# Issuing most of the input projection inside the mixers' loop

## The chip, the cores and the metric

The kernel runs on the 8 cores of one Trainium2 chip. Every core takes one prompt of 2048 tokens and 16 of the 128 sample sequences; nothing is exchanged between cores. The time is that of the device, in microseconds, for the slowest core. Each core has a matrix engine (TensorE, PE in the rows), a vector engine (VectorE, DVE), a scalar engine for functions and copies (ScalarE, ACT), GpSimd (POOL) and a queue engine for transfers (SyncE, SP). They run side by side, and each works through its own instructions in the order in which the program issues them. They wait for each other by semaphores.

## The reference

```python
for l in range(2):
    proj = h @ w_in[l]                        # 1024 -> 3864 columns, split into 19 pieces
    # A, gated delta rule: short conv + silu on q, k, v, l2 norms, beta, log_alpha,
    #    per chunk of 64 rows: a triangular solve (I + M) u = rhs, outputs, new state
    # B, HGRN2:  q = silu(bq), k = (1 - lb) * sigmoid(-bf), g = log1p(-k), v = bi
    # C, GLA:    q = cq * 32**-0.5, k = ck, v = cv, g = log_sigmoid(clr @ wg + bg) / 16
    # D, RetNet: q = rope(dq), k = rope(dk) / 8, v = dv, g = fixed per head
    # B, C, D: the same linear recurrence with a diagonal gate, chunk by chunk
    o = concat(norm(o_A) * silu(ag), norm(o_B) * silu(bg), norm(o_C) * silu(cg), norm(o_D) * silu(dg))
    x = layer_norm(ALPHA * x + o @ w_out[l])
    x = layer_norm(ALPHA * x + (silu(x @ w_g[l]) * (x @ w_u[l])) @ w_d[l])
```

Each mixer has 4 heads of 64 and a state per head that goes from chunk to chunk. Sample sequences have 4 tokens and states of their own.

## The kernel before

A core walks over its tokens in 9 tiles of 256 columns (`for ti in range(NTILES)`); the last has 64 prompt tokens and 64 sample tokens, so 128 columns. In each tile it goes through both layers: 18 tile-layers, one after the other. Activations lie with features on partitions and tokens on the free axis. All weights are first converted to bf16 and laid out in slabs in memory by 116 transfers on the POOL queue; the tile-layers then read a slab at a time over the SP queue into 4 rotating buffers (`load_slab`).

A tile-layer has these stages:

1. **Projection.** A loop over 16 slabs (`SLABS`) of about 256 columns, each with two *pieces* of 128 output features (32 pieces: aq0, aq1, ..., dg1). For a piece, 8 matmuls accumulate into a PSUM bank of 512 words taken in turn from three (`bank("big")`, banks 0, 1, 2). What empties the bank depends on the piece. Gates (ag, bg, cg, dg) and bq take one silu on ScalarE. bf takes exp, a multiply-add, a reciprocal, a clamp and a log, on ScalarE and VectorE by turns. The values bi, cv, dv take two masked copies (`vb`, one on ScalarE, one on VectorE), then 4 matmuls with the constant `I2`, then a copy into `vpair`. dq and dk take a copy, a matmul with the constant `rot` and three VectorE operations. clr takes a copy, a matmul, exp and log.
2. **Mixers.** Two Python generators, `gen_A` (delta rule) and `gen_G` (B, then C, then D), are stepped by turns: one *round* is one step of `gen_A` up to its next `yield`, then one of `gen_G`. So the generators set the order in which every engine gets its instructions. In a prompt tile `gen_A` takes 72 rounds: rounds 0 to 5 are the six short convs (VectorE, then a silu); 6 to 10 the norms of q and k and the gates, in which a matmul, a log, an exp and a VectorE product follow each other four times; 11 prepares the first head pair (copies, an `I2` product); 12 to 15 are its four chunks (scores and gate rows, banks 0 to 3, small columns in the fifth bank); 16 and 17 the decay masks; 18 to 27 the inversion of the triangular matrices by five squarings (matmuls, ScalarE copies, VectorE sums); 28 a transpose. Rounds 29 to 46 do the same for the second head pair, and 47 to 70 are the recurrence over the four chunks, in which each step needs the one before. `gen_G` has 18 steps for each of B, C and D: per head pair a cumulative sum with exponentials, two steps of masked products, one of scores and transposes; then the state and output matmuls. It ends in round 54.
3. **Norm and gate** of the outputs, another `I2` product per head pair, the output projection, layer norm, the feed-forward network, layer norm.

The helper `Tracker` records which instruction last wrote and read each *named* tile and makes an instruction wait for it; slices of a tile share its name. All matmuls stand at line 135, transposes at L139, ScalarE functions at L152, ScalarE and VectorE copies at L175 and L176, VectorE products and sums at L155, L164, L165, L171 and reciprocals at L186. The two places that the change touches most are the loop `for (c0, c1, chs) in SLABS` and the driver `_gens = [gen_A(), gen_G()]`.

## Time and profile before

| | us |
|---|---|
| time, median of 2 runs | 8571.95 (8553.91 to 8589.98) |
| the profiled execution's own time | 8490.89 |
| its span on the slowest core (core 3) | 8489.9 |
| span of the fastest core (core 4) | 8452.0 |
| TensorE busy on core 3 | 5378.6 |
| VectorE busy | 2973.4 |
| ScalarE busy | 1849.6 |

Core 3 is read everywhere below. Busy times are sums over the whole program and say little by themselves, because the stages follow each other and have different limits. A prompt tile-layer starts its projection at 3871.69 us; its mixers' first VectorE operation starts at 3932.87 us, and its output projection at 4176.90 us. In a row of a timeline the first number is the start, the second the duration of the merged instructions, and the square bracket tells how long the engine had been idle before and what it waited for.

### The profile page before, as it was taken

The page shows a single profiled execution, that of the slowest core. Times are in us where ns is not written, and L with a number is a line of the kernel's source. Part 1 is how long each engine was busy: PE and PEld are TensorE (multiplying, and loading weights), DVE is VectorE, ACT ScalarE, POOL GpSimd, SP SyncE. Part 2 cuts the span into 40 slices and gives each one's busy share as a digit, 9 for nine tenths or more (in the row PEclk, how much of TensorE's full clock was granted, in tenths as well). Part 3 has the DMA queues.
Part 4 walks back from the last instruction along what each step waited for, and adds up shares of the span by engine and source line. Part 5 has one row for each costly group of instructions (what it writes and reads, how often), then busy time and mean ns, then how long its engine had stood idle before and what let it go on. Part 6 is the DMA issues. An engine that isn't in the chain of part 4 may idle for free.

```text
span 8489.9 us, 109071 instructions; the slowest of 8 cores (8452.0 to 8489.9 us)
## 1 busy us (share of the span) xinstructions
PE 5378.6 (63%) x31440; PEld 4466.1 (53%) x31440; DVE 2973.4 (35%) x7493; ACT 1849.6 (22%) x4212; POOL 104.6 (1%) x120
## 2 busy tenths in 40 slices
PE   4757666665767676765666666757666566655454
PEld 3636556564646465654656465646555465643433
DVE  2414333333333242433333332434333333334243
ACT  2112131213131221213121212222121312121111
POOL 1110000000000000000000000000000000000000
PEclk7676766767586766676666767676767667675656
DMA  9992211213040303121120303031212103031403
GB/s 134 105 169 37 84 57 58 72 36 106 1 130 1 119 23 95 35 82 59 39 91 18 124 1 125 6 102 39 91 39 82 59 17 113 11 122 26 138 24 108
DMA packets 351701, 589.31 MB, mean 69 GB/s; under 512 B 128546, under 2 KB 212918, under 8 KB 351116
## 3 DMA queue, kind: packets, MB, share of 16 engines
q1 hardware_dynamic: 218188, 527.70, 19.7%
q0 software_dynamic: 132928, 54.63, 7.6%
q8 instruction: 266, 4.36, 0.2%
q14 instruction: 319, 2.61, 0.1%
HBM read 620.12 MB, written 71.39 MB: 81 GB/s over the span
## 4 chain that ended last, share of the span: by engine, by line
PE 54%; DVE 18%; DMA 10%; ACT 9%; issue 8%; DVEq 1%; ACTq 0%; SPq 0%
PE ps L135 53%; DMA sb_slab<-wslab 7%; DVE sb_fm L155 4%; ACT sb_fm L152 2%; DVE sb_bdt L164 2%; ACT L152 2%; PE ps L139 1%; ACT sb_bdt L152 1%; DMA sb_o_all<-xp 1%; DVE sb_fm L171 1%; ACT sb_xT L152 1%; ACT sb_x1T L152 1%; DVE sb_bdt L155 1%; DVE sb_oT L171 1%; DVEq L61 1%
## 5 line engine op out<-in xcount | busy, mean ns | idle before, releaser
L135 PE MATMUL ps<-sb_x1Tb,sb_slab 128*128 128x256 bf16 (+1 forms) x6336 | 765.1, 284 | 420.4 <-ACT sb_x1Tb L152 292.2
L135 PE MATMUL ps<-sb_c,sb_bdt 128*128 128x64 f32 x2176 | 464.6, 383 | 848.6 <-DVE sb_bdt L164 668.2
L135 PEld LDWEIGHTS ps<-sb_x1Tb,sb_slab 128*128 128x128 bf16 x6336 | 618.8, 104 | 568.7 <-issue 473.2
L135 PEld LDWEIGHTS ps<-sb_c,sb_bdt 128*128 128x128 f32 x2176 | 422.9, 288 | 923.2 <-issue 923.2
L135 PE MATMUL ps<-sb_xTb,sb_slab 128*128 128x256 bf16 (+3 forms) x4608 | 634.0, 302 | 252.5 <-ACT sb_xTb L152 201.7
L135 PEld LDWEIGHTS ps<-sb_xTb,sb_slab 128*128 128x128 bf16 (+1 forms) x4608 | 485.4, 112 | 382.8 <-issue 284.7
L135 PE MATMUL ps<-sb_bdt 128*128 128x128 f32 x3808 | 570.6, 310 | 64.2 <-ACT sb_bdt L175 56.0
L135 PEld LDWEIGHTS ps<-sb_bdt 128*128 128x128 f32 x3808 | 531.1, 222 | 100.3 <-issue 96.5
L175 ACT COPY sb_bdt<-ps 128x512 f32<-128x512 f32 (+1 forms) x405 | 218.2, 539 | 1621.3 <-PE ps L135 1594.6
L135 PE MATMUL ps<-sb_fm,sb_c 128*128 128x256 f32 (+1 forms) x1008 | 288.3, 423 | 359.9 <-DVE sb_fm L155 165.3
L155 DVE TENSOR_TENSOR sb_fm<-ps,sb_fm 128x256 bf16<-128x256 f32 (+1 forms) x396 | 162.3, 410 | 765.0 <-PE ps L135 756.9
L135 PE MATMUL ps<-sb_fm,sb_slab 128*128 128x256 bf16 (+1 forms) x3168 | 371.9, 277 | 87.9 <-DMA sb_slab<-wslab 81.1
L152 ACT ACTIVATE sb_fm<-ps 128x256 f32<-128x256 f32 (+1 forms) x666 | 240.5, 371 | 818.0 <-PE ps L135 791.6
L135 PEld LDWEIGHTS ps<-sb_fm,sb_c 128*128 128x128 f32 x1008 | 191.8, 211 | 424.0 <-issue 406.6
L135 PEld LDWEIGHTS ps<-sb_fm,sb_slab 128*128 128x128 bf16 x3168 | 300.8, 102 | 156.4 <-issue 117.4
L152 ACT ACT_TABLE_LOAD x217 | 278.4, 1283 | 267.0 <-PE ps L135 128.0
L135 PE MATMUL ps<-sb_c,sb_rowx 4*128 4x1 f32 (+1 forms) x1088 | 266.2, 353 | 88.0 <-DVE sb_rowx L155 88.0
L152 ACT ACTIVATE sb_fm<-sb_fm 128x256 f32<-128x256 f32 (+1 forms) x576 | 213.5, 400 | 425.7 <-DVE sb_fm L164 116.7
L135 PEld LDWEIGHTS ps<-sb_c,sb_rowx 4*128 4x128 f32 x1088 | 250.5, 314 | 104.3 <-issue 98.7
L155 DVE TENSOR_TENSOR sb_bdt<-ps,sb_bdt 128x512 f32<-128x512 f32 (+2 forms) x225 | 137.1, 609 | 344.5 <-PE ps L135 343.6
L135 PE MATMUL ps<-sb_bdqG,sb_bdt 128*128 128x128 f32 x816 | 145.2, 333 | 115.6 <-DVE sb_bdt L171 115.6
L171 DVE SCALAR_TENSOR_TENSOR sb_o_all<-ps,sb_colsb,sb_sm 128x64 f32<-128x64 f32 x132 | 37.5, 284 | 505.5 <-PE ps L135 505.5
(227 smaller groups left out, 8117.8 us busy)
## 6 DMA issues: line engine op xcount, KB each, us to landing
sb_slab<-wslab SPq DMA_DIRECT2D x720, 512.0 KB, 4.5
sb_slab<-wslab SPq DMA_DIRECT2D x288, 352.0 KB, 4.0
wslab<-w_in POOLq DMA_DIRECT2D x28, 512.0 KB, 64.4
wslab<-w_g POOLq DMA_DIRECT2D x22, 512.0 KB, 105.9
wslab<-w_u POOLq DMA_DIRECT2D x22, 512.0 KB, 106.6
wslab<-w_d POOLq DMA_DIRECT2D x32, 352.0 KB, 57.3
sb_o_all<-xp SPq DMA_DIRECT2D x15, 512.0 KB, 3.8
y_p<-sb_o_all SPq DMA_DIRECT2D x15, 512.0 KB, 2.7
```

What stands on the lines that cost most here:

```text
L61: self.eng[e].wait_ge(sem, val)
L135: return self.op("pe", lambda e: e.matmul(out, lhsT, rhs, start=start, stop=stop), [lhsT, rhs], [out])
L139: return self.op("pe", lambda e: e.transpose(out, in_, ident), [in_, ident], [out])
L152: return self.op("act", lambda e: e.activation(out, in_, func, **kw), rd, [out])
L155: return self.op(eng, lambda e: e.tensor_tensor(out, in0, in1, op), [in0, in1], [out])
L164: return self.op(eng, lambda e: e.tensor_scalar(out, in0, s1, None, op0), rd, [out])
L171: return self.op("dve", lambda e: e.scalar_tensor_tensor(out, in0, scalar, in1, op0, op1), rd, [out])
L175: return self.op(eng, lambda e: e.copy(out, in_), [in_], [out])
```

## The change

The projection code becomes a generator `stageA(slab_list, inter)` with a `yield` after each piece. The first 4 slabs (8 pieces: aq, ak, av, aba, ag0) are still issued in one go with the banks and buffers of before. The other 12 slabs (24 pieces) become a third generator, `stageS`, that is stepped first in each round, so one piece is issued in each of rounds 0 to 23. `gen_G` does nothing until the slabs of its mixer are issued (`sprog`): B from round 8 on, so that it ends about 8 rounds later than before.

Inside the rounds the pieces have one PSUM bank (bank 4) for everything: the projection, the `I2` product, the `rot` product and that of clr. Their temporaries are slices of `x1T` (8 slices, one name), and `vb` the two halves of `oT` (one name). Bank 4 is taken from `gen_A`, which uses bank 7 and bank 3 in its place and takes the banks of its `I2` product from 0, 1 and 2.

```diff
-        rr = {"big": [0, (0, 1, 2)], "prep": [0, (3, 4)], "G": [0, (5, 6)]}
+        rr = {"big": [0, (0, 1, 2)], "prep": [0, (3, 4)], "G": [0, (5, 6)], "S4": [0, (4,)]}
+        def tmpS():
+            t_ = x1T[:, tmps_i[0], :]
+            tmps_i[0] = (tmps_i[0] + 1) % 8
+            return t_
+        def next_vbS():
+            v_ = oT[:].bitcast(F32).rearrange("p (a c) t -> p a c t", a=2)[:, vbs_i[0], :, :]
+            vbs_i[0] = (vbs_i[0] + 1) % 2
+            return v_
-                for (c0, c1, chs) in SLABS:
-                    w = c1 - c0
-                    sv = load_slab("in", l, c0, 8, w)
-                    for (name, cc, cw) in chs:
-                        b = bank("big")
...
+                def stageA(slab_list, inter):
+                    bk = (lambda: bank("S4")) if inter else (lambda: bank("big"))
+                    tm = tmpS if inter else tmp
+                    vbf = next_vbS if inter else next_bdt
+                    for (c0, c1, chs) in slab_list:
+                        w = c1 - c0
+                        sv = load_slab("in", l, c0, 8, w)
+                        for (name, cc, cw) in chs:
+                            b = bk()
+                            for kc in range(8):
+                                T.matmul(b[0:cw, 0:nt], sv[:, kc, cc - c0:cc - c0 + cw], xTb[:, kc, 0:nt],
+                                         start=(kc == 0), stop=(kc == 7))
...
+                            elif kind == "bf":
+                                e = tm()
+                                T.act(e[:, 0:nt], ps, AF.Exp)
+                                rl = rlb[:, 2 * l + idx: 2 * l + idx + 1]
+                                T.ts(e[:, 0:nt], e[:, 0:nt], rl, ALU.mult, rl, ALU.add)
+                                kk_ = qk[("B", "k")][idx]
+                                T.recip(kk_[:, 0:nt], e[:, 0:nt])
...
+                                pb = bk()
+                                for c in range(nch):
+                                    T.matmul(pb[:, c * 64:(c + 1) * 64], vb[:, c, :], I2)
...
+                            yield
-                        pb = bank("prep")
+                        pb = bank("big")
-                        P1, P2, P3, P4, P5 = banks[0], banks[1], banks[2], banks[3], banks[4]
+                        P1, P2, P3, P4, P5 = banks[0], banks[1], banks[2], banks[3], banks[7]
-                            Q1, Q2, Q3 = (banks[2], banks[3], banks[4]) if j % 2 else (banks[0], banks[1], banks[4])
+                            Q1, Q2, Q3 = (banks[2], banks[3], banks[7]) if j % 2 else (banks[0], banks[1], banks[7])
-                            BD = banks[7] if pr == 0 else banks[4]
+                            BD = banks[7] if pr == 0 else banks[3]
                     for m in ("B", "C", "D"):
                         mi = MIX.index(m)
+                        while sprog[0] < {"B": 8, "C": 12, "D": 16}[m]:
+                            yield
-                _gens = [gen_A(), gen_G()]
+                for _ in stageA(SLABS[0:4], False):
+                    pass
+                sprog = [4]
+
+                def stageS():
+                    for k_ in range(4, 16):
+                        for _ in stageA(SLABS[k_:k_ + 1], True):
+                            yield
+                        sprog[0] = k_ + 1
+                _gens = [stageS(), gen_A(), gen_G()]
```

How the change moves instructions is shown at three places of the first tile-layer (the others are alike).

VectorE, from the last operation of the first four slabs (the copy into `sb_ba`) on. Before, the projection's own operations follow (`sb_rlb`: bf; `sb_bdt<-ps,sb_c`: the second masked copy of a value piece):

```order
L176 COPY sb_ba<-ps 8x256
L165 TENSOR_SCALAR sb_fm<-sb_fm,sb_rlb 128x256
L186 RECIPROCAL sb_fm<-sb_fm 128x256
L165 TENSOR_SCALAR sb_fm<-sb_fm 128x256
L165 TENSOR_SCALAR sb_fm<-sb_fm,sb_rlb 128x256
L186 RECIPROCAL sb_fm<-sb_fm 128x256
L165 TENSOR_SCALAR sb_fm<-sb_fm 128x256
L164 TENSOR_SCALAR sb_bdt<-ps,sb_c 128x4x64 x2
```

Now the convs come first, and the operations of bf stand between two of them:

```order
L164 TENSOR_SCALAR sb_fm<-sb_fm,sb_pp 128x256
L171 SCALAR_TENSOR_TENSOR sb_fm<-sb_fm,sb_pp 128x256 x3
L165 TENSOR_SCALAR sb_x1T<-sb_x1T,sb_rlb 128x256
L186 RECIPROCAL sb_fm<-sb_x1T 128x256
L165 TENSOR_SCALAR sb_x1T<-sb_fm 128x256
L176 COPY sb_hist<-sb_fm 128x3
L164 TENSOR_SCALAR sb_fm<-sb_fm,sb_pp 128x256
L171 SCALAR_TENSOR_TENSOR sb_fm<-sb_fm,sb_pp 128x256 x3
```

The convs no longer stand behind the whole projection; the fourth and fifth now stand behind a bf piece each.

TensorE, rounds 11 and 12 (`sb_oT`: the value pieces' `I2` product; `sb_bdt 128x64`: that of `gen_A`; `sb_bdqG` and L139: the scores and transposes of `gen_G`; `sb_rowx` and so on: a chunk of `gen_A`). Now:

```order
L135 MATMUL ps<-sb_c,sb_oT 128x64 x4
L135 MATMUL ps<-sb_c,sb_bdt 128x64 x4
L135 MATMUL ps<-sb_bdqG,sb_bdt 128x128 x4
L139 MATMUL ps<-sb_c,sb_bdt 128x128 x4
L135 MATMUL ps<-sb_xTb,sb_slab 128x256 x8
L135 MATMUL ps<-sb_c,sb_oT 128x64 x4
L135 MATMUL ps<-sb_c,sb_rowx 128x1 x3
```

Before, the chunk followed the `I2` product of `gen_A` directly. Now a score step of `gen_G` and a whole value piece, with its inner `I2` product, stand between them.

TensorE, rounds 16 to 19 (`sb_x1T,sb_c`: the `rot` product of dq and dk; `sb_bdt 128x128`: the inversion). Now:

```order
L135 MATMUL ps<-sb_xTb,sb_slab 128x256 x8
L135 MATMUL ps<-sb_x1T,sb_c 128x256
L139 MATMUL ps<-sb_c,sb_bdt 128x128 x4
L135 MATMUL ps<-sb_bdt 128x128 x8
L135 MATMUL ps<-sb_xTb,sb_slab 128x256 x8
L135 MATMUL ps<-sb_x1T,sb_c 128x256
L135 MATMUL ps<-sb_bdt 128x128 x4
```

Before, the transposes and the products of the inversion had no projection between them. Now a dk piece, with a `rot` product that waits for its copy, stands ahead of the inversion's third product.

## Rows read from the trace of the kernel before

**Rows 1.** The page's first line, busy times, granted clock and DMA in 40 slices.

```profile
span 8489.9 us, 109071 instructions; the slowest of 8 cores (8452.0 to 8489.9 us)
...
PE 5378.6 (63%) x31440; PEld 4466.1 (53%) x31440; DVE 2973.4 (35%) x7493; ACT 1849.6 (22%) x4212; POOL 104.6 (1%) x120
...
PEclk7676766767586766676666767676767667675656
DMA  9992211213040303121120303031212103031403
```

**Rows 2.** Windows of core 3, busy times of each engine by stretch.

```profile
core 3: us, PE busy (x) PEld busy (x) DVE busy (x) ACT busy (x) POOL busy (x), PEclk, DMA share, GB/s
3871.69:3932.87 61.18, 42.17 (x290) 32.45 (x290) 14.39 (x28) 20.05 (x41) 0.00 (x0) 0.84 0.36 118
3932.87:3953.80 20.93, 5.72 (x36) 4.94 (x36) 18.02 (x50) 10.82 (x21) 0.00 (x0) 0.63 0.15 50
3953.80:3983.36 29.56, 9.87 (x31) 6.77 (x31) 13.02 (x33) 9.37 (x22) 0.00 (x0) 0.50 0.00 0
3983.36:4010.65 27.29, 26.03 (x105) 23.17 (x105) 4.27 (x11) 1.55 (x4) 0.00 (x0) 0.50 0.00 1
4010.65:4014.12 3.47, 3.47 (x18) 3.47 (x17) 3.36 (x7) 0.00 (x0) 0.00 (x0) 0.50 0.00 0
4014.12:4037.46 23.34, 21.79 (x161) 20.58 (x162) 11.89 (x27) 10.13 (x22) 0.00 (x0) 0.86 0.01 1
4093.41:4136.83 43.42, 28.20 (x122) 24.61 (x120) 10.23 (x41) 4.04 (x18) 0.00 (x0) 0.56 0.00 1
1100.10:1405.00 304.90, 202.96 (x1101) 176.37 (x1102) 118.24 (x285) 67.44 (x154) 0.00 (x0) 0.65 0.09 27
7560.70:7912.80 352.10, 177.08 (x731) 114.00 (x732) 146.12 (x376) 53.21 (x161) 0.00 (x0) 0.58 0.17 46
```

**Rows 3.** Timeline of TensorE, projection stage: start, us, what, idle before.

```profile
3871.69 11.70 PE L135 MATMUL ps<-sb_xTb,sb_slab 128*128 128x256 bf16 x80 [10.76 <-ACT sb_xTb L152]
3883.55 3.65 PE L135 MATMUL ps<-sb_xTb,sb_slab 128*128 128x256 bf16 x32 [0.16 <-ACT sb_fm L152]
3895.15 1.94 PE L135 MATMUL ps<-sb_c,sb_bdt 128*128 128x64 f32 x8 [7.95 <-DVE sb_bdt L164]
3896.88 1.92 PE L135 MATMUL ps<-sb_xTb,sb_slab 128*128 128x256 bf16 x8
...
3908.92 1.08 PE L135 MATMUL ps<-sb_c,sb_bdt 128*128 128x64 f32 x8 [1.31 <-DVE sb_bdt L164]
...
3920.40 0.67 PE L135 MATMUL ps<-sb_fm,sb_c 128*128 128x256 f32 x2 [1.71 <-ACT sb_fm L175]
```

**Rows 4.** Timeline of VectorE, the same tile-layer.

```profile
3880.77 0.41 DVE L176 COPY sb_ba<-ps 8x256 f32<-8x256 f32 x1 [10.73 <-PE ps L135]
...
3887.83 1.75 DVE L186 RECIPROCAL sb_fm<-sb_fm 128x256 f32<-128x256 f32 x1
...
3932.87 0.34 DVE L164 TENSOR_SCALAR sb_fm<-sb_fm,sb_pp 128x256 f32<-128x256 f32 x1
3933.33 1.67 DVE L171 SCALAR_TENSOR_TENSOR sb_fm<-sb_fm,sb_pp 128x256 f32<-128x256 f32 x3
```

**Rows 5.** Timeline of ScalarE: a masked copy, and the first norm.

```profile
3928.64 0.47 ACT L152 ACTIVATE sb_bdt<-ps,sb_c 128x256 f32<-128x256 f32 x1 [1.78 <-PE ps L135]
...
3956.32 1.28 ACT L152 ACT_TABLE_LOAD   x1 [1.94 <-DVE sb_fm L164]
3957.61 0.92 ACT L152 ACTIVATE sb_fm<-sb_fm 128x256 f32<-128x256 f32 x2
```

**Rows 6.** Timeline of TensorE, a norm matmul and a score product of the diagonal mixers.

```profile
3954.44 1.19 PE L135 MATMUL ps<-sb_fm,sb_c 128*128 128x256 f32 x2 [8.33 <-ACT sb_fm L152]
...
3960.64 1.92 PE L135 MATMUL ps<-sb_bdqG,sb_bdt 128*128 128x128 f32 x8
```

**Rows 7.** Timeline of TensorE in the delta recurrence over chunks.

```profile
4118.67 0.66 PE L135 MATMUL ps<-sb_sm,sb_TT 128*128 128x64 f32 x2 [0.90 <-DVE sb_sm L164]
```

More of the change, by code:

```diff
@@ L474, in tmp @@
             return t_
-        tmpg_i, tmpd_i = [0], [0]
+        tmpg_i, tmpd_i, tmps_i, vbs_i = [0], [0], [0], [0]
+        def tmpS():
[6 more added lines that the diff above has]
+            return v_
         def tmpG():
@@ L714, in build_program @@
-                if dbg == "proj" and l == 0 and ti in (0, 8):
-                    o_ = 0 if ti == 0 else 2048
-                    T.dma(dbg_d[:, o_ + 0:o_ + nt], qk[("B", "q")][0][:, 0:nt])
-                    T.dma(dbg_d[:, o_ + 256:o_ + 256 + nt], qk[("B", "k")][1][:, 0:nt])
-                    T.dma(dbg_d[:, o_ + 512:o_ + 512 + nt], qk[("B", "g")][1][:, 0:nt])
-                    T.dma(dbg_d[:, o_ + 768:o_ + 768 + nt], qk[("C", "g")][0][:, 0:nt])
-                    T.dma(dbg_d[:, o_ + 1024:o_ + 1024 + nt], qk[("D", "q")][1][:, 0:nt])
-                    T.dma(dbg_d[:, o_ + 1280:o_ + 1280 + nt], qk[("D", "k")][0][:, 0:nt])
-                    T.dma(dbg_d[:, o_ + 1536:o_ + 1536 + 256], vpair[("B", 1)][:].rearrange("p c v -> p (c v)"))
-                    T.dma(dbg_d[:, o_ + 1792:o_ + 1792 + nt], xT[:, 3, 0:nt])
@@ L852, in gen_A @@
                             T.act(vbd[:, 0:nch, sl], v3(cs[4 + pr]), AF.Copy, scale=rmc)
-                        pb = bank("prep")
+                        pb = bank("big")
                         for c in range(nch):
@@ L1081, in build_program @@
                             _gens.remove(g_)
+                if dbg == "proj" and l == 0 and ti in (0, 8):
+                    o_ = 0 if ti == 0 else 2048
+                    T.dma(dbg_d[:, o_ + 0:o_ + nt], qk[("B", "q")][0][:, 0:nt])
+                    T.dma(dbg_d[:, o_ + 256:o_ + 256 + nt], qk[("B", "k")][1][:, 0:nt])
+                    T.dma(dbg_d[:, o_ + 512:o_ + 512 + nt], qk[("B", "g")][1][:, 0:nt])
+                    T.dma(dbg_d[:, o_ + 768:o_ + 768 + nt], qk[("C", "g")][0][:, 0:nt])
+                    T.dma(dbg_d[:, o_ + 1024:o_ + 1024 + nt], qk[("D", "q")][1][:, 0:nt])
+                    T.dma(dbg_d[:, o_ + 1280:o_ + 1280 + nt], qk[("D", "k")][0][:, 0:nt])
+                    T.dma(dbg_d[:, o_ + 1536:o_ + 1536 + 256], vpair[("B", 1)][:].rearrange("p c v -> p (c v)"))
+                    T.dma(dbg_d[:, o_ + 1792:o_ + 1792 + nt], xT[:, 3, 0:nt])
                 oa = o_all[:, 0:nch, :, :]
```

124 lines of the change are left out of this document (56 added, 68 removed).

## The prediction

> **What bounds the kernel now.** I read the page first: the span, the busy shares and the granted clock [rows 1]. No engine is full; TensorE, the busiest, works 63% of the span, and its clock moves between its levels all the time. So the limit is looked for stage by stage, in windows of one tile-layer [rows 2]. The projection up to the first conv takes 61.2 us, with TensorE busy for 42.2 of them at a clock of 0.84. The mixers then fall into stretches with different limits. Convs (20.9 us): VectorE is busy for 18.0. Norms and gates (29.6 us): nobody is full, it is a chain from engine to engine. Chunks of the first head pair (27.3 us): TensorE is busy for 26.0, at a clock of 0.50. Decay (3.5 us) and inversion (23.3 us): TensorE again, now at 0.86. The last stretch, the recurrence (43.4 us), is a chain once more: TensorE waits 0.90 us for VectorE before a step of 0.66 us [rows 7]. Another prompt tile-layer gives the same total for projection and mixers, 304.9 us against 64.3 + 241 here; the last tile's takes 352.1 us [rows 2]. Within the projection, the timeline of TensorE [rows 3] shows where it stands still: 7.95 us for the two bf pieces, 1.31 us inside each value piece, 0.7 to 1.7 us inside clr, dq and dk.
>
> **What the change removes.** The convs need only the first four slabs. VectorE's last operation of these, the copy into `sb_ba`, starts at 3880.77 and lasts 0.41 [rows 4], so the first conv can start 3881.2 - 3871.7 = 9.5 us after the projection starts, not 61.2 us after it. That is **-51.7 us** per prompt tile-layer. Against it stand 24 pieces that must be paid in rounds 0 to 23. Loads cost nothing: the mixers use no DMA to speak of (share 0.00 in rows 2), and the order on the SP queue stays; the 4 buffers come free later but are wanted later too.
>
> **What it adds**, stretch by stretch, each against its own row of rows 2. A piece of 8 matmuls takes 3.65 / 4 = 0.91 us at the high clock and 1.92 us at the low one, an `I2` product 1.08 or 1.94, a `rot` product 0.67 or 1.19, a function or copy on ScalarE 0.4 to 0.5 [rows 3, 5, 6]. About 0.1 us goes by at each hand-over.
>
> *Convs, rounds 0 to 5.* One conv is 0.34 + 1.67 us plus a short copy, 2.3 us, and `gen_G`'s work is gone, so six take 13.8 us. Rounds 3 and 4 have a bf piece: its exp stands on ScalarE behind the silu of the conv before it, and these two functions need a table load between them, of 1.28 us, that starts only when the wait is over [rows 5]. Then VectorE does bf's 0.4 + 1.75 + 0.3 us ahead of the next conv (the reciprocal by its row, the two short ones by a conv's first operation, rows 4). Silu, load, exp, bf, then conv: 0.5 + 1.28 + 0.4 + 0.1 + 2.6 + 2.3 = 7.2 us; in round 4 a load for the silu comes on top, 8.4; in round 5 that load, the silu and a value piece, 5.2. Together 3 x 2.3 + 7.2 + 8.4 + 5.2 = 27.7 us: **+6.8**.
>
> *Norms and gates, rounds 6 to 11.* Before, a round with a table load took 1.4 (a matmul of 1.19 and the hand-over) + 2.8 (load 1.28, log and exp 0.92, VectorE 0.4) + 1.0 (the product and the square) = 5.2 us [rows 5, 6]. Now the piece stands first in both queues: its matmuls, 1.92, must end before its silu, and the log stands behind that silu. Round 6 has a value piece with its `I2` product: 5.5 us. Round 7: 5.2 + 1.92 - 0.4 + 0.2 = 6.9. Round 8: one more load, 8.3. Round 9: 5.6, behind `gen_G`'s exponentials. Rounds 10 and 11: 14.1 for the gate chain as before, and 3.9 because ScalarE holds cv0's copy into `vpair` (which waits for an `I2` product) ahead of `gen_A`'s masked copies. Sum 44.3 us against 29.6: **+14.8**.
>
> *Chunks, rounds 12 to 15.* TensorE is full, so all counts: 4 pieces x 1.92 = 7.7, the `I2` product 1.9, the one of clr 0.7, the waits inside cv1 and clr 1.3 + 0.9, and 2.6 because the chunk's rows (`sb_rowx`) stand on VectorE behind clr's last operation. Sum **+15.0**; `gen_G` brings as much as it did.
>
> *Decay, rounds 16 and 17, up to the transposes.* Now 3.5 us, because VectorE's mask operations follow each other. With dq0, dq1 and dk0 ahead of them, VectorE first waits for a piece (1.92), a copy (0.5), a `rot` product (1.3) and does three operations (1.3, by 0.4 to 0.5 each), partly behind each other since the slices of `x1T` share a name. I count 5.0 + 2.7 + 2.8 + 5.0 = 15.5 us: **+12.0**.
>
> *Inversion, rounds 18 to 23.* At the high clock: dk1 2.5 us, dv0 and dv1 2.7 and 3.0 (piece 0.91, `I2` 1.08, the rest waiting), dg0 1.6 (a table load ahead of the inversion's copy), dg1 1.0: **+10.8**.
>
> *The 8 rounds by which `gen_G` is late.* D's second half falls into the recurrence: two score steps of 1.92 us for the products alone [rows 6], a cumulative sum with its exponentials, masked products, all in a chain that has idle time but no room in its order. Less is left for the second head pair's chunks, 3 or 4 us. I take **+8.0**; the ends are 0 (all in idle time) and 14.
>
> *Clock.* Where a score step and a piece stand together, over 3.8 us without a wait between them, TensorE's clock may rise for a moment: **-2.5**. The row speaks for little more: through the whole chunk stretch, with TensorE busy for 26.0 of 27.3 us, the granted clock was 0.50, that is 1.2 GHz [rows 2]. The Trainium skill ("TensorE: Matmul & The Clock Gate", Part 1) has it that the slow level is the default and that sustained activity releases it; by that rule denser rounds could run at 2.4 GHz, which is the second rival below.
>
> Sum per prompt tile-layer: -51.7 + 6.8 + 14.8 + 15.0 + 12.0 + 10.8 + 8.0 - 2.5 = **+13.2 us**. There are 16 of them. The very first I count at nothing, because the weights' conversion sets its end (DMA at 99% in the first slices, rows 1). In the last tile the pieces have 128 columns and the projection is shorter; I put +2 us on each of its two. 15 x 13.2 + 4 = 202 us on 8490.9, the profiled execution's own time: 8693. The median of the runs, 8571.95, is 1.0095 times that execution, so I forecast 8693 x 1.0095 = **8775 us**, 2.4% slower. A measurement of this kernel tells about 2% from no change, that is 8400 to 8743.
>
> **The rivals.**
>
> *Overlap works (24%).* The chain waits of the convs, norms and decay hide their pieces, and only TensorE's own time counts: 2 + 5 + 10.3 + 4 + 9 + 4 = 34.3 against 51.7, so -17.4 us. For it: TensorE has 15 idle us in the convs and 20 in the norms [rows 2]. Against it: the pieces don't only need TensorE, they stand in the queues of ScalarE and VectorE ahead of the chain. 8490.9 - 15 x 17.4 - 16 = 8214, times 1.0095: 8292 us.
>
> *The chunks run at the high clock (20%).* In the projection, which is made of these pieces, the clock was 0.84 in spite of gaps of 1.31 us. If it holds from round 11 to 17, the 42 us of the chunk stretch shrink by 12, so that +1.2 us are left: 8513, or 8595 us, no change.
>
> *One bank is the bound (12%).* A piece can't start before the last reader of bank 4, and each such wait stops TensorE for all three generators. If the inner waits double, from about 15 us to 30, +28 us: 8915, or 9000 us.
>
> **How the numbers follow.** The forecast has 44%; its own range is 8620 to 8930, from `gen_G`'s late work at 0 or 14 and the other waits at a few us to both sides; 8 of the 44 fall within 2%. The range over all cases is 8320 to 9020: it reaches nearly to the first rival's value and takes in the third. Faster by over 2%: 22% (20 from the overlap, 2 from the clock). Within 2%: 30% (8, 18 from the clock, 4 from the overlap). Slower: 48% (36 + 12).
>
> **What the changed profile would show.** The first conv some 10 us after the projection's start, whatever comes after. In the windows by round: about 28, 44, 42, 16 and 34 us where 21, 30, 27, 3.5 and 23 stand now; if norms and decay keep their 30 and 3.5, the overlap rival is right. 12 table loads a tile-layer in place of 10 in these two stages, by my count of the functions in the new order. The granted clock in the chunks: 0.5 or so for the forecast, near 1 for the second rival. Waits of TensorE before bank 4's pieces for a ScalarE copy, short in the forecast, and over 1 us each in the third. I would be wrong above all in taking the ScalarE and VectorE queues as chains that nothing fills: if they are ahead of TensorE at the start of a round, half of these terms vanish.

## The result and the profile after

The changed kernel takes 8770.87 us (median of 11 runs, 8746.90 to 8796.52), the kernel before, on the same chip, 8552.93 (10 runs). The ratio is **1.0288, 95% interval 1.0256 to 1.0320**: 2.9% slower. It is taken over the runs in which neither half of the chip fell behind at a lower granted clock, which is why it is not the 1.0255 of these two medians. The forecast was 8775 us, or 1.024 by ratio. That the two times lie only 4 us apart is partly luck; the part on the prediction shows where.

The profiled execution took 8758.13 us, 267 more than that of before. Its page, for [rows 1]:

```profile
span 8757.1 us, 108983 instructions; the slowest of 8 cores (8733.1 to 8757.1 us)
...
PE 5488.6 (63%) x31440; PEld 4474.3 (51%) x31440; DVE 2972.8 (34%) x7493; ACT 1892.0 (22%) x4252; POOL 104.6 (1%) x120
...
PEclk7666767766676767675676767676767667675656
DMA  9991211212030303121030303031211203031313
```

No engine is fuller than it was. TensorE does the same 31440 matmuls in 110 us more, since more of their time falls at the low clock (mean granted clock of the core 0.686, before 0.693); the rest is waiting.

The windows of core 1, in the tile-layer that stands where that of [rows 2] stood. They run from the projection's start to the first conv, then over convs, norms and gates, chunks, decay, inversion; the last one is the recurrence:

```profile
core 1: us, PE busy (x) PEld busy (x) DVE busy (x) ACT busy (x) POOL busy (x), PEclk, DMA share, GB/s
4004.57:4013.80 9.23, 9.22 (x61) 6.92 (x62) 0.34 (x1) 2.24 (x6) 0.00 (x0) 0.73 0.36 115
4013.80:4041.08 27.28, 9.73 (x61) 6.82 (x59) 16.13 (x37) 11.78 (x19) 0.00 (x0) 0.67 0.28 89
4041.08:4082.90 41.82, 18.89 (x76) 11.86 (x75) 14.89 (x37) 15.33 (x34) 0.00 (x0) 0.54 0.11 38
4082.90:4122.27 39.37, 34.89 (x147) 28.30 (x148) 9.34 (x19) 5.87 (x13) 0.00 (x0) 0.54 0.09 27
4122.27:4138.77 16.50, 10.02 (x39) 6.40 (x38) 8.07 (x20) 3.59 (x7) 0.00 (x0) 0.60 0.10 32
4138.77:4178.38 39.61, 31.14 (x219) 28.01 (x219) 11.52 (x28) 14.31 (x29) 0.00 (x0) 0.86 0.13 41
...
4236.06:4291.70 55.64, 37.23 (x152) 33.67 (x152) 18.20 (x61) 6.24 (x24) 0.00 (x0) 0.55 0.00 1
```

The first conv starts 9.2 us after the projection, not 61.2. All of this, and more, is paid again by the later stretches: 27.3, 41.8, 39.4, 16.5 and 39.6 us where 20.9, 29.6, 27.3, 3.5 and 23.3 stood, and 55.6 for the recurrence's 43.4.

**How a round looks.** TensorE of the changed kernel, convs and norms (start, us, what, idle before):

```profile
4031.48 1.87 PE L135 MATMUL ps<-sb_xTb,sb_slab 128*128 128x256 bf16 x8 [7.24 <-ACT sb_x1T L152]
4039.20 1.94 PE L135 MATMUL ps<-sb_c,sb_oT 128*128 128x64 f32 x8 [5.86 <-DVE sb_hist L176]
...
4046.77 1.17 PE L135 MATMUL ps<-sb_fm,sb_c 128*128 128x256 f32 x2
4047.73 1.92 PE L135 MATMUL ps<-sb_xTb,sb_slab 128*128 128x256 bf16 x8
4053.38 1.19 PE L135 MATMUL ps<-sb_fm,sb_c 128*128 128x256 f32 x2 [3.73 <-DVE sb_fm L155]
4054.36 1.91 PE L135 MATMUL ps<-sb_xTb,sb_slab 128*128 128x256 bf16 x8
4061.29 1.19 PE L135 MATMUL ps<-sb_fm,sb_c 128*128 128x256 f32 x2 [5.01 <-DVE sb_fm L179]
```

ScalarE over the same rounds:

```profile
4049.74 0.38 ACT L152 ACTIVATE sb_fm<-ps 128x256 f32<-128x256 f32 x1 [2.30 <-PE ps L135]
4050.14 1.28 ACT L152 ACT_TABLE_LOAD   x1
4051.43 0.92 ACT L152 ACTIVATE sb_fm<-sb_fm 128x256 f32<-128x256 f32 x2
4056.36 1.28 ACT L152 ACT_TABLE_LOAD   x1 [4.00 <-PE ps L135]
4057.65 0.38 ACT L152 ACTIVATE sb_fm<-ps 128x256 f32<-128x256 f32 x1
4058.05 1.28 ACT L152 ACT_TABLE_LOAD   x1
4059.35 0.92 ACT L152 ACTIVATE sb_fm<-sb_fm 128x256 f32<-128x256 f32 x2
```

And VectorE:

```profile
4054.75 0.42 DVE L164 TENSOR_SCALAR sb_fm<-ps 128x256 f32<-128x256 f32 x1 [1.52 <-PE ps L135]
4060.38 0.42 DVE L171 SCALAR_TENSOR_TENSOR sb_fm<-sb_fm 128x256 f32<-128x256 f32 x1 [5.21 <-ACT sb_fm L152]
```

Follow the round from 4053.38 to 4061.29, 7.9 us. TensorE does the norm's matmul (`sb_fm,sb_c`), then the piece (1.91). ScalarE has waited 4.00 us for the piece, because its silu stands ahead of the norm's log; a load, the silu, a load back, and only at 4059.35 log and exp, though VectorE had their input ready at 4055.2. TensorE meanwhile stands idle for 5.01 us. Its idle time did not hide the piece: part of it was made by the piece. Before, a round with one load took 5.2 us [rows 5, 6].

**All tile-layers.** One tile-layer tells little of a mean, so the next table gives the mean of tile-layers 1 to 15 (counted from 0) on the slowest core of each profiled run, in us between the starts of named operations in the trace: the projection's first matmul, the first and the sixth conv, the first copy into `sb_vpA`, the first write of `sb_att`, the two writes of `sb_TT`, the first reduction into `sb_nstat`, and the output projection; at the end the table loads in it.

| kernel | to 1st conv | convs | norms, gates | chunks, decay | rest, inversion | 2nd head pair | recurrence | to output | sum | loads |
|---|---|---|---|---|---|---|---|---|---|---|
| before | 63.1 | 17.7 | 34.2 | 26.3 | 25.0 | 57.4 | 44.9 | 39.4 | 308.0 | 10 |
| the change | 8.8 | 25.4 | 46.6 | 48.4 | 41.3 | 59.1 | 56.0 | 39.3 | 324.8 | 12 |
| e1 | 62.0 | 10.7 | 30.1 | 26.8 | 25.9 | 58.5 | 55.5 | 39.4 | 308.8 | 6 |
| e2 | 9.2 | 24.8 | 45.9 | 48.9 | 41.9 | 58.7 | 55.6 | 39.3 | 324.3 | 12 |
| e3 | 9.0 | 25.2 | 43.5 | 37.8 | 33.4 | 76.3 | 58.7 | 39.3 | 323.1 | 14 |
| e4 | 41.9 | 29.9 | 57.1 | 27.6 | 24.9 | 56.4 | 45.4 | 39.4 | 322.6 | 12 |
| e5 | 18.0 | 62.3 | 38.0 | 26.9 | 25.7 | 60.2 | 47.0 | 39.4 | 317.3 | 8 |
| e8 | 9.2 | 21.9 | 43.4 | 47.6 | 46.7 | 58.0 | 56.1 | 39.4 | 322.3 | 14 |
| e11 | 20.5 | 10.6 | 48.7 | 57.3 | 29.1 | 58.6 | 55.8 | 39.4 | 320.0 | 4 |
| e6 | 56.7 | 17.3 | 34.1 | 26.3 | 24.5 | 58.5 | 44.5 | 40.7 | 302.6 | 10 |
| e7 | 20.5 | 63.9 | 34.8 | 26.3 | 30.0 | 64.9 | 48.2 | 40.6 | 329.0 | 8 |
| e9 | 9.4 | 10.8 | 83.7 | 26.3 | 26.3 | 61.8 | 51.8 | 39.4 | 309.4 | 2 |
| e10 | 9.1 | 10.9 | 79.6 | 26.1 | 26.9 | 61.9 | 51.2 | 40.6 | 306.4 | 4 |
| e12 | 9.0 | 10.9 | 92.0 | 23.1 | 25.4 | 52.3 | 43.6 | 40.6 | 296.9 | 4 |

The change costs 16.85 us in each of these 15, so 253. The other three tile-layers bring 23: the first takes 331 instead of 313 us, the last two 356 and 353 instead of 352 and 352. That makes 276; the span grew by 267, so some 9 us come back between the tile-layers. (The profiled execution of e9 took 8608.58 us, 100 more than that kernel's median, so its row is too long: on core 1 of the same execution the sum is 306.6. In e9 to e12 the sixth conv starts before the projection is over; "norms, gates" then holds the rest of the projection.)

### The profile page after: what moved, and what is told of

Read it like the earlier page. It is cut to its first block, busy times and chain, and to the rows that moved or that the text cites. A ratio compares the mean times of both kernels' runs of the same rounds, so it can differ in the third digit from the quotient of the medians.

```text
span 8757.1 us, 108983 instructions; the slowest of 8 cores (8733.1 to 8757.1 us)
## 1 busy us (share of the span) xinstructions
PE 5488.6 (63%) x31440; PEld 4474.3 (51%) x31440; DVE 2972.8 (34%) x7493; ACT 1892.0 (22%) x4252; POOL 104.6 (1%) x120
## 4 chain that ended last, share of the span: by engine, by line
PE 52%; DVE 18%; DMA 10%; ACT 9%; issue 9%; DVEq 1%; ACTq 0%; SPq 0%
PE ps L135 51%; DMA sb_slab<-wslab 7%; DVE sb_fm L155 4%; ACT L152 2%; PE ps L139 2%; ACT sb_fm L152 2%; ACT sb_x1T L152 1%; DVE sb_bdt L164 1%; DVE sb_bdt L155 1%; DMA sb_o_all<-xp 1%; DVE sb_fm L171 1%; ACT sb_xT L152 1%; DVE sb_oT L171 1%; ACT sb_bdt L152 1%; DVEq L61 1%
## 5 line engine op out<-in xcount | busy, mean ns | idle before, releaser
L135 PE MATMUL ps<-sb_xTb,sb_slab 128*128 128x256 bf16 (+3 forms) x4608 | 791.9, 339 | 471.8 <-ACT sb_xTb L152 202.1
L135 PEld LDWEIGHTS ps<-sb_xTb,sb_slab 128*128 128x128 bf16 (+1 forms) x4608 | 522.5, 122 | 711.4 <-issue 573.5
L135 PE MATMUL ps<-sb_c,sb_bdt 128*128 128x64 f32 x1360 | 319.4, 412 | 498.0 <-DVE sb_bdt L164 414.0
L135 PEld LDWEIGHTS ps<-sb_c,sb_bdt 128*128 128x128 f32 x1360 | 291.4, 315 | 530.6 <-issue 530.6
L152 ACT ACTIVATE sb_fm<-ps 128x256 f32<-128x256 f32 (+1 forms) x594 | 219.3, 372 | 898.2 <-PE ps L135 895.5
L135 PE MATMUL ps<-sb_c,sb_oT 128*128 128x64 f32 x816 | 157.8, 355 | 346.0 <-DVE sb_kTbd L164 138.2
L135 PE MATMUL ps<-sb_fm,sb_c 128*128 128x256 f32 (+1 forms) x864 | 232.6, 414 | 197.0 <-DVE sb_fm L155 107.7
L135 PEld LDWEIGHTS ps<-sb_c,sb_oT 128*128 128x128 f32 x816 | 143.0, 263 | 382.8 <-issue 382.8
L135 PEld LDWEIGHTS ps<-sb_fm,sb_c 128*128 128x128 f32 x864 | 166.9, 210 | 236.6 <-issue 220.1
L155 DVE TENSOR_TENSOR sb_attG<-ps,sb_c 128x512 f32<-128x512 f32 (+1 forms) x120 | 73.4, 612 | 608.6 <-PE ps L135 595.7
```

Source lines behind the costliest of these rows:

```text
L135: return self.op("pe", lambda e: e.matmul(out, lhsT, rhs, start=start, stop=stop), [lhsT, rhs], [out])
L152: return self.op("act", lambda e: e.activation(out, in_, func, **kw), rd, [out])
L155: return self.op(eng, lambda e: e.tensor_tensor(out, in0, in1, op), [in0, in1], [out])
```

## The experiments

Each ratio is to the kernel before, run on the same chip in the same session, with its 95% interval in brackets.

### Where the cost sits: e1 to e3

**e1** is the kernel before, with `gen_G` told to wait 8 rounds, as it does in the change:

```
 def gen_G():
+    for _ in range(8):
+        yield
```

> The kernel before, with nothing changed but that gen_G (mixers B, C, D) starts in round 8 instead of round 0, as it does in the change. If the late gen_G is a cost of its own (queue theory): the second half of the mixers, from the second head pair on, grows by 9 to 13 us a prompt tile-layer, and the six convs shrink by about 6 us because VectorE is theirs alone; net +5 us, ratio to before 1.005 to 1.015. If the late gen_G only fills idle time (overlap rival): the convs' gain alone is left, ratio 0.985 to 0.99.

Ratio 1.0049 [1.0009, 1.0089], at the lower edge of what I gave. The late end costs 11.7 us (second head pair and recurrence, 114.0 against 102.3) and gives back 11.2 in convs and norms. In windows of the recurrence, before and e1:

```profile
3610.40:3655.31 44.91, 29.48 (x123) 25.85 (x121) 10.83 (x44) 4.14 (x18) 0.00 (x0) 0.54 0.00 1
```

```profile
3600.53:3655.73 55.20, 35.61 (x156) 32.13 (x153) 19.41 (x65) 6.13 (x24) 0.00 (x0) 0.59 0.00 1
```

Of the 33 extra matmuls 32 are `gen_G`'s. So a late `gen_G` alone is worth 0.8 us a tile-layer. And e1 is the right thing to hold the change against, for in both `gen_G` is equally late: the change saves 53.2 us in the projection for 24 pieces, **2.22 each**, and pays 14.7 (convs, 6 pieces) + 16.5 (norms, gates, 6) + 37.1 (up to the inversion's end, 12) = 68.3, **2.84 each**: 2.5, 2.7 and 3.1 by stage. These 15 us, plus 1.0 later, are the 16.0 between the sums.

**The clock's part in it.** Up to the inversion's end both kernels do the same 595 matmuls. The windows of this whole stretch, in the tile-layer of the windows above, e1 (core 1) and then the change (core 1), columns as before:

```profile
3871.94:4026.08 154.14, 97.18 (x595) 80.10 (x596) 57.95 (x134) 44.31 (x100) 0.00 (x0) 0.73 0.17 54
4004.57:4175.69 171.12, 113.56 (x595) 88.18 (x596) 57.60 (x133) 50.56 (x101) 0.00 (x0) 0.65 0.15 49
```

The change takes 17.0 us more; TensorE is busy for 16.4 us more, at a granted clock of 0.65 instead of 0.73, and idle for 57.6 us instead of 57.0. So none of the idle time was filled, and nearly the whole loss against e1 stands in the same matmuls taking longer. In the mean of the 15 tile-layers it is 13.4 of 15.1 us, and the eight matmuls of a piece alone take 1.53 us in the change and 1.09 in e1. The longer matmuls and the queues can't be told apart by this, since a chain without overlap also has to wait for every slower matmul; no run held the clock fixed.

**e2** gives the pieces of the first rounds three banks in place of one:

```
-"S4": [0, (4,)]
+"S4": [0, (4,)], "S3": [0, (3, 4, 7)]     # S3 for pieces of rounds 0 to 10
```

> The changed kernel, with banks 3, 4 and 7 by turns for the pieces of rounds 0 to 10, where gen_A does not use 3 and 7, and bank 4 alone from round 11 on. Queue theory: the pieces already run ahead of what empties them, ratio to before 1.024 to 1.030, against 1.029 for the change (under 4 us a tile-layer gained). One-bank rival: convs and norms lose half of their +20 us, ratio 1.00 to 1.01.

1.0299 [1.0221, 1.0378], as expected; no stage moved by over 0.7 us. The rival of the one bank falls, for the rounds in which it was tried. For the later rounds the trace of the change has the price: from `sb_vpA` to the inversion's end TensorE waits 1.8 us a tile-layer ahead of the projection matmuls of all 12 pieces together, at most four times.

**e3** cuts a piece in two at its inner product, so that TensorE's queue holds other work while the copy is made:

```
 (after vb is written; after lrT; after raw)
+if inter:
+    yield
 ...T.matmul of I2, wgc, rot
```

> The changed kernel, with one more yield inside each value, dq, dk and clr piece, between the copy and the matmul that needs it, so that gen_A's and gen_G's instructions stand between the two; the pieces then take 35 rounds in place of 24, and B starts 2 rounds later. If the waits inside the pieces are paid in full (about 12 us a tile-layer by their gaps) and nothing else: ratio 0.99 to 1.00. Queue theory, in which the ends of the pieces still stand ahead of the chain on ScalarE and VectorE and B gets later: 1.015 to 1.025. If the waits inside the pieces cost nothing: 1.03 or more.

1.0269 [1.0201, 1.0337], a little above what I gave: chunks 10.7 us shorter, inversion 7.9; but there are more rounds with a piece now, and they reach into the second head pair, +17.2, and the recurrence, +2.7. The cost moved with the work.

### Is it TensorE's idle time that hides a piece: e4, e8, e5

**e4** leaves only the last 12 pieces in the rounds, those of rounds 0 to 11, where TensorE is idle most, and none in the full chunks:

```
-for _ in stageA(SLABS[0:4], False):
+for _ in stageA(SLABS[0:10], False):
...
-for k_ in range(4, 16):
+for k_ in range(10, 16):
```

> The changed kernel, with slabs 0 to 9 (20 pieces, both bf among them) issued ahead of the rounds and only the last 12 pieces inside, in rounds 0 to 11, where TensorE has idle time; gen_G starts in round 0 again, and the chunks and the inversion hold no pieces. Queue theory: the first conv starts some 22 us earlier than before; convs and norms grow by 6 to 8 and 10 to 13 us; ratio to before 0.99 to 1.005. Overlap rival (idle TensorE hides pieces): convs and norms grow by under 5 us together, ratio 0.96 to 0.97. If pieces cost the same wherever they stand: half of the change's loss, 1.014.

1.0252 [1.0190, 1.0315]. **My expectation failed**, and so did the 1.014 for pieces that cost the same everywhere. Chunks, inversion and recurrence are back within 1.3 us of before, as they should be; but convs (+12.2) and norms and gates (+22.8) take 35.0 us more for 12 pieces, 2.9 each, where the projection gave back 21.2, 1.8 each. Idle TensorE hides nothing there. The clock has a part in this too: the eight matmuls of these pieces take 1.65 us each here, 1.11 in the projection of before.

**e8** adds to e2 a yield between a piece's matmuls and what empties the bank, so that ScalarE never waits for matmuls issued in the same round; the piece generator takes two steps a round, so that it is still one piece:

```
 T.matmul(...)   # 8 of them
+if inter:
+    yield
 ps = b[0:cw, 0:nt]
```

> The kernel e2 (the change with banks 3, 4 and 7 in rounds 0 to 10), with one more yield in each piece between its 8 matmuls and what empties their bank: in each round the piece of the round before is emptied, which needs no wait, and then the matmuls of this round's piece are issued. Queue theory (ScalarE and VectorE stand at the head of each round waiting for the piece's own matmuls, 1.9 us at the low clock, while the chain's log and exp stand behind): norms and gates shrink by 8 to 10 us a tile-layer against e2, the chunks by up to 2; ratio to before 0.995 to 1.008. If the piece costs because TensorE, VectorE or ScalarE have the work to do at all, wherever its order: under 2 us, ratio 1.024 to 1.030.

1.0279 [1.0225, 1.0333]: failed as well. The ratio came out as I had given for the other case, in which a piece costs because the engines have its work to do at all. ScalarE, rounds of the norms:

```profile
4021.12 0.37 ACT L175 COPY sb_vpB<-ps 128x256 f32<-128x256 f32 x1 [2.88 <-PE ps L135]
4021.51 1.28 ACT L152 ACT_TABLE_LOAD   x1
4022.80 0.93 ACT L152 ACTIVATE sb_fm<-sb_fm 128x256 f32<-128x256 f32 x2
4023.75 1.28 ACT L152 ACT_TABLE_LOAD   x1
4025.04 0.39 ACT L152 ACTIVATE sb_fm<-ps 128x256 f32<-128x256 f32 x1
4026.62 1.28 ACT L152 ACT_TABLE_LOAD   x1 [1.19 <-DVE sb_fm L164]
```

The silu has its matmuls ready and waits no more, but the loads on both sides of it stay in the chain, and so does the value piece's copy, which waits 2.88 us for its inner product. Convs gained 2.9 us against e2, norms and gates 2.5, and the inversion lost 4.8. That the wait taken out uncovered the next one is my reading of these rows; no run shows it by itself.

**e5** puts four pieces in a round, on banks 3, 4 and 7, so that all 24 are gone before the norms:

```
+for _ in range(4):        # in each round
+    next(s_)
```

> The changed kernel, with four pieces a round in place of one, so that all 24 pieces are issued in rounds 0 to 5, beside the convs alone, with banks 3, 4 and 7 by turns; gen_G starts in round 2. Queue theory (a conv is VectorE work that a stream of pieces can hide, since the pieces are then the longer chain): projection and convs together take 60 to 68 us where they took 81 before, norms, chunks and inversion are as before; ratio 0.955 to 0.975. If convs and pieces only add up (9 + 54 + 11 to 18): ratio 0.99 to 1.00.

1.0225 [1.0162, 1.0288], failed. Projection and convs take 80.3 us together, before 80.8, and in e1, without `gen_G` beside the convs, 72.7: convs and pieces did not overlap at all. TensorE:

```profile
3979.69 1.94 PE L135 MATMUL ps<-sb_c,sb_oT 128*128 128x64 f32 x8 [12.81 <-DVE sb_oT L164]
```

The wait behind the bf pieces is 12.81 us where it was 7.95 [rows 3]: VectorE's share of each piece now stands behind a conv of 2 us, whatever is ready.

### What a piece brings into the queues: e11, e6, e7, e9

**e11** is the change with its pieces in another order: bf and clr (which need VectorE and exp) go ahead of the rounds, the convs get the six silu pieces, norms and chunks those that only copy, the four silu pieces of cg and dg come last. The slabs in short, with `|` where the rounds begin:

```
-aq ak av aba+ag0 | ag1+bq0 bq1+bf0 bf1+bi0 bi1+bg0 bg1+cq ck+cv0 cv1+clr cg dq dk dv dg
+aq ak av aba bf clr | ag bq bg bi cq+ck cv dq dk dv cg dg
```

> The changed kernel with its slabs recut and put in another order, 22 pieces in the rounds instead of 24: bf0, bf1 and clr (exp, ln, reciprocal) go ahead with the first seven; rounds 0 to 5 (convolutions) get the six silu pieces ag, bq, bg; then the pieces that only copy (bi, cq, ck, cv, dq, dk, dv) beside norms, chunks and decay; the four silu pieces cg, dg last. Theory (contents of the queues): the convolutions fall from 25 to 15-19 us, the norms and gates from 46.5 to 38-43, table loads from 12 to 8 or 9, the projection grows from 9 to 16-18: net -4 to -10 us a tile-layer against the change, ratio to the kernel before 1.000 to 1.018. Rival (number of pieces alone counts): only the two pieces fewer count, the stages together lose at most 2 us, ratio 1.024 to 1.03.

1.0210 [1.0121, 1.0298], between what I gave for the theory and for the rival; the interval reaches into both. Its parts tell more than its sum. **Convs: 10.6 us with six pieces beside them, against 10.7 in e1 with none.** A conv is VectorE work, and these pieces don't touch VectorE; here the overlap is complete, though the pieces' matmuls ran mostly at the low clock (1.61 us for eight). Table loads fell from 12 to 4. But norms and gates did not get shorter, 48.7 us, nor chunks and decay, 57.3. TensorE, the four norm matmuls and a value piece, and ScalarE's one load among them:

```profile
3561.08 0.77 PE L135 MATMUL ps<-sb_fm,sb_c 128*128 128x256 f32 x2
...
3564.54 1.26 PE L135 MATMUL ps<-sb_c,sb_oT 128*128 128x64 f32 x8 [1.47 <-DVE sb_oT L164]
3569.52 1.19 PE L135 MATMUL ps<-sb_fm,sb_c 128*128 128x256 f32 x2 [3.72 <-DVE sb_fm L155]
...
3574.73 0.78 PE L135 MATMUL ps<-sb_fm,sb_c 128*128 128x256 f32 x2 [2.31 <-DVE sb_fm L179]
...
3579.52 1.19 PE L135 MATMUL ps<-sb_fm,sb_c 128*128 128x256 f32 x2 [2.89 <-DVE sb_fm L155]
```

```profile
3566.28 1.28 ACT L152 ACT_TABLE_LOAD   x1
```

Here the sum of the stage hides what a load costs, because e11 put value pieces where the silu pieces had been. The three rounds between norm matmuls, mean of the 15 tile-layers, in us:

| kernel | 1st round | 2nd | 3rd |
|---|---|---|---|
| e1, no pieces | 5.3, 1 load | 4.0, no load | 4.1, no load |
| the change | 6.6, silu piece, 1 load | 7.9, silu piece, 2 loads | 5.2, cq, no load |
| e11 | 9.6, value piece, 1 load | 5.2, cq, no load | 5.5, ck, no load |

So a piece with one function or copy costs 1.1 to 1.4 us in such a round, the two loads that a silu brings with it come to 2.7 more (7.9 against 5.2), and a value piece costs 4.3, through its matmuls, its masked copies on ScalarE and VectorE and its second product.

**e6** is the kernel before with its eight gate pieces (matmuls and one silu) moved into the recurrence, one in three rounds, behind the steps of `gen_A` and `gen_G`:

```
+def gates():
+    while not arec[0]:        # set when gen_A reaches the recurrence
+        yield
+    ... a piece of ag, bg, cg, dg; then three yields
+_gens = [gen_A(), gen_G(), gates()]
```

> The kernel before, with the slabs cut so that the eight gate pieces (ag, bg, cg, dg: 8 matmuls and one silu) have slabs of their own, and these issued one in three rounds in the recurrence, after gen_A's and gen_G's steps, where TensorE waits 1.9 us in each 4.75. Everything else stays in the projection. Overlap as such: the projection gets 8 to 11 us shorter, the recurrence 0 to 4 us longer; ratio 0.98 to 0.99. If a piece in the rounds costs 2.6 to 3.2 us there as it does in the chunks: +10 to +14 against -10, ratio 1.00 to 1.01.

**0.9928 [0.9890, 0.9966]**: 0.7% faster than before, between what I gave for the two cases. TensorE in the recurrence of e6:

```profile
3571.81 0.53 PE L135 MATMUL ps<-sb_sm,sb_TT 128*128 128x64 f32 x2
...
3575.31 1.91 PE L135 MATMUL ps<-sb_xTb,sb_slab 128*128 128x256 bf16 x8
3577.01 0.53 PE L135 MATMUL ps<-sb_sm,sb_TT 128*128 128x64 f32 x2
```

A step takes 5.20 us with the piece in it. Before, from this row to that of [rows 7], it took 4.74, with a wait of 0.90 at that place:

```profile
4113.93 0.66 PE L135 MATMUL ps<-sb_sm,sb_TT 128*128 128x64 f32 x2 [0.90 <-DVE sb_sm L164]
```

The piece of 1.91 costs 0.46 here, and the stage as a whole nothing (44.5 us against 44.9). In this tile-layer part of that is the clock: the first half of the stretch, where `gen_G` still works, was granted 0.73, before 0.58. The projection got only 6.4 us shorter, 0.8 a piece, and 1.3 us come back in the stage behind the recurrence.

**e7** is e6 and e5 together.

> The edits of e5 and e6 together: 17 pieces in rounds 0 to 4 beside the convs, the eight gate pieces in the recurrence. If the two gains add: ratio 0.94 to 0.965. If the shorter projection no longer hides the convs: no better than e5, 0.955 to 0.975.

1.0457 [1.0411, 1.0504], the worst of all, so failed: convs 63.9, second head pair 64.9, and the last two tile-layers worse too. I did not take its stages apart further.

**e9** is the kernel before with only the convs laid beside the projection, one behind each of six pieces that take only a silu:

```
+if name in ("ag0", "ag1", "bq0", "bq1", "bg0", "bg1"):
+    next(_conv)               # one conv, split off gen_A
 slabs: aq ak av aba ag bq bg cg dg bf clr bi cq+ck cv dq dk dv
```

> The kernel before, with other work laid beside the projection: the slabs are recut so that the ten pieces whose only function is silu stand together right behind the pieces that the convolutions read, and the six convolutions are issued one behind each of the first six of these pieces (ag, bq, bg); the rest of gen_A and gen_G start after the projection as before. Theory now (what a piece and its partner bring into the in-order queues of ScalarE and VectorE sets the price, since here both sides need only the silu table and VectorE has no piece work): the convolutions (17.7 us a tile-layer in the kernel before, 10.7 without gen_G beside them) vanish as a stage, the projection grows by 2 to 5 us, table loads fall from 10 to 8 or fewer; gen_G then starts six rounds later against gen_A, which costs some 9 us in the recurrence and gives back 2 to 4 in the norms, as e1 showed. Net -4 to -9 us a tile-layer, ratio 0.982 to 0.993. Rival (each piece beside other work costs about 3 us instead of 2.2 whatever it holds): the projection grows by 6 x 0.8 and by the convolutions' own 10 us besides, net +5 us or more, ratio 1.01 or above.

1.0010 [0.9965, 1.0055]: above what I gave. Up to `sb_vpA` it is 11.2 us faster than before (103.8 against 115.0). Second head pair and recurrence give it all back, 113.6 against 102.3. `gen_G` starts six rounds later against `gen_A`; I put it down to that and had under-counted it, and e12 tries it.

### The version that beats both: e10, e12

**e10** is e9 with cg and dg moved into the recurrence (not in the last tile, where e6 had lost 15 us a tile-layer).

> e9 with the four pieces cg and dg moved on into the recurrence as e6 moved eight (one in three rounds, silu alone), except in the last tile, where they stay in the projection. Theory: what e9 gives plus about half of the 6.4 us a tile-layer that e6 saved, and without e6's loss of 15 us in each of the last two tile-layers: ratio 0.976 to 0.988. If the gains don't add (ScalarE then changes tables in the recurrence, where gen_G's later end now brings exponentials), the ratio stays within 0.004 of e9's or above it.

0.9916 [0.9872, 0.9960], 0.009 better than e9 though a little above my bounds. The last tile did not get its 15 us back (368 and 372) although its gates stay in the projection, so in e10, as in e9, their placing is not what it loses by.

**e12** takes the lateness away: bf, bi and clr are put ahead, and behind each of the ten last pieces `gen_G` takes a step, on mixer B.

```
+if name in ("cq", "ck", "cv0", "cv1", "dq0", "dq1", "dk0", "dk1", "dv0", "dv1"):
+    next(_G)
 dq, dk:  tmp() -> tmpS()      # x1T, as in the change
```

> e10 with gen_G started earlier: slabs bf, bi and clr stand ahead of cq, ck, cv, dq, dk, dv, and behind each of these ten pieces gen_G takes one step (it works on mixer B then, whose inputs are complete); the temporaries of dq and dk come from x1T, as in the change. e10 saved 15.8 us a tile-layer from the projection's start to gen_A's first value copy (99.6 against 115.0 us) and lost 4.6 in the second head pair and 6.3 in the recurrence, which I put down to gen_G's late end. Theory (late gen_G): with gen_G ten steps ahead the second head pair and the recurrence fall back from 61.9 + 51.2 to 100-106 us together, and these steps cost 0 to 6 us beside pieces that only copy: ratio 0.970 to 0.985. Rival (gen_G's steps cost in the projection what they save later, as e1 showed for the convolutions): start to value copy grows by 8 us or more, ratio 0.988 to 0.996 as e10's. Second rival (the loss in e10 is not gen_G's end but something of its own): the second head pair and the recurrence stay above 110 us.

**0.9828 [0.9774, 0.9881]**: 8342.68 us (median of 6 runs), 1.7% faster than before. In windows up to `sb_vpA`, over the second head pair, and over the recurrence, e10 and then e12:

```profile
3349.10:3445.05 95.95, 52.03 (x313) 38.33 (x313) 44.57 (x104) 27.98 (x71) 0.00 (x0) 0.75 0.24 78
...
3497.28:3558.80 61.52, 50.67 (x291) 46.14 (x290) 22.88 (x51) 11.45 (x26) 0.00 (x0) 0.69 0.00 1
3558.80:3612.41 53.61, 39.03 (x187) 34.30 (x186) 17.18 (x58) 8.95 (x29) 0.00 (x0) 0.58 0.07 20
```

```profile
3313.99:3425.40 111.41, 64.69 (x357) 49.09 (x358) 47.23 (x114) 28.88 (x73) 0.00 (x0) 0.68 0.20 67
...
3473.97:3527.08 53.11, 48.99 (x282) 45.45 (x282) 24.87 (x57) 12.12 (x28) 0.00 (x0) 0.68 0.00 1
3527.08:3569.24 42.16, 27.11 (x139) 22.88 (x138) 10.06 (x39) 6.42 (x22) 0.00 (x0) 0.69 0.07 25
```

Second head pair and recurrence fall from 113.1 to 95.9 us (means), below my 100 to 106; the ten steps cost 12.3 in the projection, twice my upper bound. Chunks and inversion give 4.5 back. The time fell all the same, so the rival by which one pays for the other is wrong here, though right in its direction.

## Why the prediction was right

The outcome, its sign and most stages came out as forecast. By its own steps, in the tile-layer of the windows above against that of [rows 2]:

- *The start of the convs*: -51.7 forecast, -52.0 measured.
- *Convs*: +6.8, measured +6.4. The two long rounds are there: TensorE's waits of 7.24 and 5.86 us are those behind the bf pieces.
- *Norms and gates*: +14.8 (44.3 less 29.6 is 14.7), measured +12.3. By round, from norm matmul to norm matmul, 6.6 and 7.9 where I had 6.9 and 8.3.
- *Chunks*: +15.0, less 2.5 for the clock, measured +12.1. *Decay*: +12.0, measured +13.0.
- *Inversion*: +10.8, measured **+16.3**. The mis-sized term. TensorE's busy time there grew by 9.4 us (31.14 for 21.79), of which I had 7.4; its idle time by 6.9 (8.5 for 1.6), of which I had 3.4. I had taken the whole stretch at the high clock, but dk1's matmuls took 1.92 us instead of 0.91. The waits ahead of the value pieces' inner products are longer than the products:

```profile
4144.23 1.92 PE L135 MATMUL ps<-sb_xTb,sb_slab 128*128 128x256 bf16 x8
...
4151.20 1.08 PE L135 MATMUL ps<-sb_c,sb_oT 128*128 128x64 f32 x8 [1.41 <-DVE sb_oT L164]
...
4159.82 1.08 PE L135 MATMUL ps<-sb_c,sb_oT 128*128 128x64 f32 x8 [1.47 <-DVE sb_oT L164]
```

  e3 made this stage 7.9 us shorter, but it moved pieces away from it too, so that it doesn't split the term further.
- *`gen_G`'s 8 rounds*: +8.0 within 0 to 14. Measured: 55.6 - 43.4 = +12.2 in the recurrence and 1.7 in the second head pair; e1, where nothing else is changed, has 11.7.
- *Clock*: -2.5. No row of before showed this term. Afterwards the chunks were granted 0.54 where 0.50 stood, and with the term taken off, the chunks' +12.5 is close to the +12.1 measured. The second rival (high clock in the chunks) is wrong. The Trainium skill ("TensorE: Matmul & The Clock Gate", Part 1) has it that activity releases the slow level; this row does not bear it out, for with TensorE busy for 34.9 of 39.4 us the granted clock stayed near 1.2 GHz.
- *Table loads*: 12 in place of 10, as counted.

These make +22.0 us for that tile-layer, where I had +13.2; the difference is the inversion (+5.5) and `gen_G` (+5.9) less the norms (2.5). The mean of the 15 is +16.85, since the tile-layer that I had read is one of the shorter of before (305 against 308.0 us) and this one of the longer of after. So the sum was 3.7 us short a tile-layer, 55 us in all.

**The luck in the time.** For the profiled execution I had 8693 us and it took 8758: 65 us short: these 55 and 18 of the first tile-layer, less what came back between the tile-layers. I had then multiplied by 1.0095, the ratio of median to profiled execution of two runs before. For the changed kernel that ratio came out as 1.0014. Had I forecast with it, I would have said 8706, still slower and in the range, but 65 us off and not 4.

**Wrong in kind** was one step: that the first tile-layer costs nothing because the weights' conversion sets its end. It costs 17.7 us (331 against 313), as much as the others, although DMA has the digit 9 in these slices in both pages. (The digit says 90% or more; the 99% of the prediction is not in the row.) I didn't test what bounds it.

**The rivals.** "Overlap works" would have needed idle TensorE to hide the pieces of convs and norms. e4 put this to the test and gives 2.9 us for a piece there. "One bank": e2, no effect in rounds 0 to 10, and 1.8 us of waits in the later ones. What the pieces pay for is shown in part. In the convs it is what they bring onto VectorE and the changes between exp and silu: with neither, in e11, nothing is paid. In the norms the rounds of e11 price the parts: loads, value pieces, and 1.1 to 1.4 us for every other piece; taking away the wait for the piece's own matmuls (e8) gained 2.5 us there. In the chunks TensorE is busy for 34.9 of 39.4 us, so there its own time counts. **What neither the forecast nor its rivals named** is that the same matmuls would run at a lower granted clock inside the rounds (0.65 against e1's 0.73), which by size is 13.4 of the 15.1 us that the pieces cost on top. The forecast had it inside its terms, as 1.92 us for a piece, but not as a cause. Why the clock is lower there is open, and so is what the order in the queues would cost at an equal clock. What stays open besides: why the last tile lost 15 to 20 us a tile-layer in e6, e9 and e10 but 2 to 3 in e12.

## What to carry to other kernels

Work laid beside a chain was free, or nearly, only where it did not stand in a queue ahead of what the chain needs next; so count every engine that the inserted piece touches, not the idle time of its main one. Here pieces of matmul + silu were free beside VectorE's convs and cost 0.46 us in a recurrence step, and the pieces of the change, with copies, exponentials and a second product, cost 2.5 to 3.1 us each, more than the 2.2 they cost alone. Count TensorE's time at the clock of the place where the work goes, not of the place it comes from: eight matmuls took 1.09 us in the projection and 1.53 in the rounds. And when one generator of several is held back, look for its end: 8 rounds of delay came back as 11.7 us of tail, and ten steps of lead took 17.2 us off it.
